# Gate products of the merge inside the last HGRN tiles, and a new order of steps in two stages of a hybrid decoder layer

### What is the reference?

```python
xn = rmsnorm(x, g_pre_mix)
(hg_q, hg_f, hg_i, hg_gate, gdn_qkv, gdn_z, gdn_a, gdn_b, mem_q, gates) = _split_in(xn @ w_in)
f = lb + (1.0 - lb) * jax.nn.sigmoid(hg_f.astype(F32))
logf = jnp.log(f)
hk = 1.0 - f
...
o_hg = (rmsnorm(o_hg, g_hg_out.reshape(HG_HEADS, HG_DV))
        * jax.nn.silu(hg_gate.astype(F32)).reshape(B, T, HG_HEADS, HG_DV))
...
g_hg, g_gdn, g_mem = jnp.split(jax.nn.sigmoid(gates), N_BRANCH, axis=-1)
merged = g_hg * (o_hg @ w_br_hg) + g_gdn * (o_gdn @ w_br_gdn) + g_mem * (o_mem @ w_br_mem)
h = x + rmsnorm(merged @ w_out, g_post_mix)
```

### Which lines change?

1. All times of both stages are new numbers, which gives a new order. In the mix stage the samples' HGRN steps (A8) now come ahead of all steps of K; the B steps come earlier against the others; ve comes later. In the GDN stage the changes of order are few; the sample window's streams get shifts of their own (`sample_L` and so on).
2. The eight loads of whg are split into a stream W: four are issued after the sample's last convolution products, when only the lower half of whg's place is free, and four where all eight stood.
3. A new stream x in the mix stage makes the first `EARLY` = 5 gate products of the merge on PE, with banks of the mix stage, and their tanh on ACT, among the steps of the last two B tiles. Tanh 2 to 4 get buffers of their own, over the HGRN buffers of windows that are done. The loads for it become a step w at the same place in POOL's order.
4. Four more gate products (5 to 8) follow the last step of the mix stage on PE; branch 0 comes after them, and from then on gates run up to nine ahead.

```diff
 TIMES = {
     "period": 28.0,
-    "A": (0.0, 2.0, 6.0, 8.0, 10.0, 12.0, 14.0, 17.5, 21.0, 24.5),
-    "B": (1.0, 4.0, 10.2, 10.5, 12.5, 14.5),
-    "M": (0.0, 2.5, 5.0, 6.4, 8.9, 11.4),
-    "M_at": 4.5,
+    "A": (0.0, 2.3, 5.8, 9.9, 12.5, 13.9, 17.4, 19.9, 23.2, 24.4),
+    "B": (0.1, 3.1, 8.3, 8.7, 11.6, 13.6),
+    "M": (0.1, 3.4, 4.7, 7.1, 9.2, 11.7),
+    "M_at": 4.6,
     "M_pitch": 14.6,
-    "A8": (0.0, 1.2, 3.2, 5.2, 7.2, 9.2, 11.2, 13.2, 15.2, 18.2),
-    "A8_at": -29.4,
-    "K": (-0.2, 3.4, 8.4, 12.4, 16.4),
-    "K_at": -27.0,
...
+    "A8": (-24.6, -23.4, -15.5, -14.7, -11.5, -11.4, -10.6, -10.2, -8.9, -8.4),
+    "A8_at": -31.4,
+    "K": (-6.0, -0.9, 6.5, 8.9, 10.4),
+    "K_at": -25.6,
...
-    "ve": (-0.8,),
-    "ve_at": 220.0,
...
+    "ve": (-0.9,),
+    "ve_at": 223.6,
+    "x": (7.7, 9.5),
+    "x_at": 230.2,
+    "x_pitch": 2.4,
+    "w": (5.1,),
+    "w_at": 220.0,
 }
...
     "B": (-91.6, -81.4),
-    "E": (-80.0, -69.2),
+    "E": (-81.7, -74.7),
+    "W": (495.1, 508.4),
...
+    "sample_E": -8.6,
...
-        def st_l(j):
-            if GW[j][4]:
-                e.wait_ge(g_pe, "qs", 8, 1, 1)
-                e.wait_ge(g_dve, "kn", 8)
-                for k in range(8):
-                    e.dma(whg[:, k, :], w_hg[:, k, :]).then_inc(*wb_ld[k].up("hgrn"))
-            yield
...
+        def st_w(_):
+            e.wait_ge(g_pe, "cv", 8, 5)
+            for k in range(4):
+                e.dma(whg[:, k, :], w_hg[:, k, :]).then_inc(*wb_ld[k].up("hgrn"))
+            yield
+            e.wait_ge(g_pe, "qs", 8, 1, 1)
+            e.wait_ge(g_dve, "kn", 8)
+            for k in range(4, 8):
+                e.dma(whg[:, k, :], w_hg[:, k, :]).then_inc(*wb_ld[k].up("hgrn"))
+            yield
...
+        def gx(n, s):
+            if s == 0:
+                gate_product(e, bank(("act", "x", n, 1), r_act, "th", n), n)
...
+        def gx(n, s):
+            if s == 1:
+                if n == 0:
+                    e.wait_ge(m_pe, "q", 15)
+                elif n == 2:
+                    e.wait_ge(h_pool, "kt", 7)
+                    e.wait_ge(h_dve, "qt", 7, 1)
+                gate_tanh(e, PS[mbk["th", n]], n)
...
+    def gate_product(e, ps, n):
+        fc, t0, W = MG[n // 3]
+        e.wait_ge(r_wg[fc % 3], fc)
+        for k in range(8):
+            m = e.mm(ps[:, 0:W], wg[fc % 3][:, k, n % 3, :], xnT[:, k, t0:t0 + W], start=(k == 0), stop=(k == 7))
+        m.then_inc(*r_pe.up("g", n))
...
+    def gate_tanh(e, ps, n):
+        W = MG[n // 3][2]
+        e.wait_ge(r_pe, "g", n)
+        e.act(th_of(n)[:, 0:W], ps[:, 0:W], AF.Tanh, scale=0.5).then_inc(*r_act.up("th", n))
...
-        for n in range(3 * len(MG) + 2):
-            if n < 3 * len(MG):
-                gate(n)
-            if n >= 2:
-                branch(n - 2)
+        for n in range(EARLY, EARLY + 4):
+            gate(n)
+        for n in range(3 * len(MG)):
+            if EARLY + 4 <= n + 2 < 3 * len(MG):
+                gate(n + 2)
+            branch(n)
...
-                if n > 1:
-                    e.wait_ge(r_dve, "st", n - 2)
-                e.act(mgth[n % 2][:, 0:W], PS[MA[n % 4]][:, 0:W], AF.Tanh, scale=0.5).then_inc(*r_act.up("th", n))
+                if n >= EARLY:
+                    e.wait_ge(r_dve, "st", n - 2 if n >= EARLY + 2 else n % 2)
+                    gate_tanh(e, PS[MA[n % 4]], n)
```

More of the change, by code:

```diff
@@ L281 @@
     "G_pitch": 6.6,
-    "H": (0.0, 3.5),
+    "H": (0.1, 3.6),
     "H_at": 68.0,
-    "H_pitch": 6.5,
-    "k": (0.0, 3.1),
-    "k_at": 124.6,
+    "H_pitch": 6.6,
+    "k": (0.0, 3.4),
+    "k_at": 128.0,
     "k_pitch": 5.5,
-    "v": (2.5,),
-    "v_at": 186.4,
+    "v": (0.9,),
+    "v_at": 187.1,
     "v_pitch": 3.9,
[L291 to L295, removed]
-    "h_at": 67.0,
[L297 to L300, removed]
-    "ve": (-0.8,),
-    "ve_at": 220.0,
+    "g": (-3.7,),
+    "g_at": 2.5,
+    "ge": (-12.1, 7.0, 9.1, 13.8),
+    "ge_at": 53.2,
+    "h": (-0.2,),
+    "h_at": 67.0,
+    "he": (6.1, 9.3, 10.0, 11.8),
+    "he_at": 116.7,
+    "m": (-3.8, 2.8, 4.3, 5.2),
+    "m_at": 174.1,
+    "ve": (-0.9,),
[5 more added lines that the diff above has]
+    "w_at": 220.0,
 }
@@ L305 @@
     "pe": {},
-    "act": {'B': {1: 1.9, 2: 1.4, 4: 0.1, 0: 0.6, 5: 0.1}, 'M': {4: 0.5}, 'k': {1: 1.7}, 'G': {0: 0.2}},
+    "act": {'B': {1: 1.9, 2: 1.4, 4: 0.1, 0: 0.6, 5: 0.3}, 'M': {4: 0.5}, 'G': {0: 0.2}},
     "dve": {'A': {3: 0.9}},
-    "pool": {'B': {3: 0.7}, 'k': {1: 2.6}},
+    "pool": {'B': {3: 0.7}, 'k': {1: 2.6, 0: 1.2}, 'A': {4: 3.2}},
 }
@@ L311 @@
     "period": 66.0,
[L312 to L316, removed]
-    "B": (-91.6, -81.4),
-    "E": (-80.0, -69.2),
+    "L": (0.0, 5.9, 11.8, 15.8, 19.9, 31.2, 32.5, 36.9, 42.5, 47.2, 54.9, 57.2, 67.1),
+    "R": (67.5, 72.1, 79.8, 92.1, 98.6, 117.3, 123.1, 130.9),
+    "G": (-63.0, -57.6, -50.2),
+    "A": (-72.7, -66.4, -64.4, -62.1, -54.8, -50.8, -50.7, -50.0, -46.7, -35.9, -30.6, -26.8, -21.2),
+    "P": (-19.8, -15.4, -10.8, 0.6),
+    "B": (-91.6, -81.4),
+    "E": (-81.7, -74.7),
+    "W": (495.1, 508.4),
+    "sample_L": 1.1,
+    "sample_R": 1.1,
+    "sample_G": 0.5,
+    "sample_A": -0.2,
+    "sample_P": 0.2,
+    "sample_B": -0.2,
+    "sample_E": -8.6,
     "N": (-5.5, -0.5, 2.9, 6.2, 7.9),
@@ L323 @@
     "N2_pitch": 9.1,
-    "C": (-118.0, -103.1, -74.4, -41.1),
+    "C": (-118.0, -102.2, -76.8, -41.0),
 }
 GLAGS = {
[4 rows of a table removed]
[4 rows of a table added]
 }
@@ L704, in gdn_order @@
                 for s, t in enumerate(GTIMES[stream]):
-                    steps.append((GTIMES["period"] * j + t, len(steps), (stream, j, s)))
+                    at = GTIMES["period"] * j + t + (GTIMES["sample_" + stream] if j == GLAST else 0.0)
+                    steps.append((at, len(steps), (stream, j, s)))
+        for s, t in enumerate(GTIMES["W"]):
+            steps.append((t, len(steps), ("W", 0, s)))
         for ti in range(NX.ntiles):
@@ L1650, in build_program @@
     s_c = [sig("sample_cache_loaded%d" % i, 16) for i in range(2)]
+    EARLY = 5
     def mix_order():
@@ L1673, in mix_order @@
                     put(TIMES[stream + "_at"] + TIMES[stream + "_pitch"] * u + t, stream, u, s)
-        for stream in ("g", "ge", "h", "he", "m", "ve"):
+        for n in range(EARLY):
+            for s, t in enumerate(TIMES["x"]):
+                put(TIMES["x_at"] + TIMES["x_pitch"] * n + t, "x", n, s)
+        for stream in ("g", "ge", "h", "he", "m", "ve", "w"):
             for s, t in enumerate(TIMES[stream]):
@@ L2438, in pool_mix, with wl @@
         e.wait_ge(s_pool, "DM0")
-        run_mix(e, "pool", {"A": ha, "g": gi, "G": gu, "H": hu, "he": he, "k": mk, "v": mv})
-        pool_merge_weights(e)
+        def wl(_, s):
+            pool_merge_weights(e)
+        run_mix(e, "pool", {"A": ha, "g": gi, "G": gu, "H": hu, "he": he, "k": mk, "v": mv, "w": wl})
     def sp_mix(e):
@@ L2475, in build_program @@
     mgth = [A.new("mgth%d" % i, [128, 512], F32) for i in range(2)]
+    mgth_early = [A.at("mgthe%d" % i, [128, 512], F32, OFF_MRG + 4224 + 2048 * i) for i in range(3)]
+    A.off = OFF_MERGE_TH + 4096
     mgacc = A.new("mgacc", [128, 512], F32)
@@ L2490, in build_program, with th_of @@
     r_wg = [sig("gate_weights_loaded%d" % i, 16) for i in range(3)]
+    def gate_product(e, ps, n):
[8 more added lines that the diff above has]
+        e.act(th_of(n)[:, 0:W], ps[:, 0:W], AF.Tanh, scale=0.5).then_inc(*r_act.up("th", n))
+    def th_of(n):
+        return mgth_early[n - 2] if 2 <= n < EARLY else mgth[n % 2]
     def pe_merge(e):
         def gate(n):
-            fc, t0, W = MG[n // 3]
-            ps = PS[MA[n % 4]]
             e.wait_ge(*turn(e, MA[n % 4], r_act, "th", n))
[L2497 to L2500, removed]
+            gate_product(e, PS[MA[n % 4]], n)
         def branch(n):
@@ L2544, in dve_merge @@
                     dst = mgterm
-                e.stt(dst[:, 0:W], mgth[n % 2][:, 0:W], 1.0, PS[MB[n % 4]][:, 0:W], ALU.add, ALU.mult).then_inc(*r_dve.up("st", n))
+                e.stt(dst[:, 0:W], th_of(n)[:, 0:W], 1.0, PS[MB[n % 4]][:, 0:W], ALU.add, ALU.mult).then_inc(*r_dve.up("st", n))
     def load_gates(e, fc):
```

15 lines of the change are left out of this document (7 added, 8 removed), and 8 rows, old and new, of the table GLAGS.

### Where does the old version spend its time?

The page is one execution under the profiler, slowest core; times in us unless marked ns, Lnnn a source line. Parts: engine busy times, 40 slices in busy tenths (PEclk is TensorE's granted clock), DMA queues, the critical chain, the costliest instruction groups (busy, mean ns, idle before and its releaser), DMA issues.

```text
span 1634.6 us, 29672 instructions; the slowest of 8 cores (1614.0 to 1634.6 us)
## 1 busy us (share of the span) xinstructions
PE 1426.9 (87%) x12327; PEld 879.4 (54%) x12438; DVE 786.4 (48%) x1248; ACT 695.3 (43%) x1344; POOL 548.1 (34%) x582
## 2 busy tenths in 40 slices
PE   3678888887569888888699999999999999999996
PEld 2467767666447667666444444445444444444542
DVE  4676666556427778565622222248532332323421
ACT  2786666566535556666522222256212112112221
POOL 4434555544424233212133333357322112112102
PEclk9789999898779878998699999999999999999998
DMA  8426656541776343423651111033751432423311
GB/s 178 111 85 80 102 87 88 76 67 28 134 145 166 93 117 117 78 40 66 109 111 32 27 27 27 14 114 112 245 194 72 149 114 100 150 98 109 137 52 46
DMA packets 44886, 159.21 MB, mean 97 GB/s; under 512 B 6444, under 2 KB 7696, under 8 KB 43664
## 3 DMA queue, kind: packets, MB, share of 16 engines
q0 software_dynamic: 31296, 110.49, 32.2%
q1 hardware_dynamic: 13456, 46.82, 8.3%
HBM read 191.34 MB, written 36.36 MB: 139 GB/s over the span
## 4 chain that ended last, share of the span: by engine, by line
PE 71%; DVE 10%; ACT 9%; DMA 4%; issue 3%; POOL 2%; POOLq 0%; DVEq 0%; ACTq 0%; SPq 0%
PE psum L106 69%; PE psum L111 2%; ACT L116 2%; ACT glnv L116 1%; DMA wkv<-w_mem_kv 1%; DMA wfi<-w_ffn_in_h 1%; DVE hS L121 1%; ACT mP L116 1%; DVE hth L158 1%; ACT hln L116 1%; ACT gth L116 1%; DVE xs L127 1%; DVE gGT L158 1%; DMA new_gdn_p<-gS 0%; DMA decay_h<-gGT 0%
## 5 line engine op out<-in xcount | busy, mean ns | idle before, releaser
L106 PE MATMUL psum<-hnT,wfi 128*128 128x512 bf16 (+1 forms) x1727 | 313.6, 341 | 5.0 <-DMA wfi<-w_ffn_in_h 3.4
L106 PEld LDWEIGHTS psum<-hnT,wfi 128*128 128x128 bf16 x1760 | 147.8, 98 | 169.2 <-DMA wfi<-w_ffn_in_h 4.2
L106 PE MATMUL psum<-xnT,wgate 128*128 128x512 bf16 (+1 forms) x937 | 190.2, 345 | 1.2
L116 ACT ACTIVATE fth<-psum 128x512 f32<-128x512 f32 x110 | 57.5, 523 | 235.3 <-PE psum L106 229.2
L116 ACT ACTIVATE mgth<-psum 128x512 f32<-128x512 f32 (+1 forms) x120 | 62.0, 522 | 197.7 <-DVE mgterm L133 116.5
L133 DVE SCALAR_TENSOR_TENSOR fs<-fth,psum 128x512 f32<-128x512 f32 x110 | 65.4, 594 | 143.4 <-ACT fth L116 142.6
L106 PEld LDWEIGHTS psum<-xnT,wgate 128*128 128x128 bf16 x960 | 83.2, 99 | 93.3 <-issue 3.6
L106 PE MATMUL psum<-wfoa,actT 128*128 128x512 bf16 (+1 forms) x566 | 129.7, 379 | 0.6
L101 POOL DMA_DIRECT2D wfi<-w_ffn_in_h x88 | 47.1, 536 | 234.4 <-PE psum L106 230.4
L106 PE MATMUL psum<-xnT,whg 128*128 128x256 bf16 (+1 forms) x864 | 101.3, 277 | 0.0
L133 DVE SCALAR_TENSOR_TENSOR mgterm<-mgth,psum 128x512 f32<-128x512 f32 (+1 forms) x80 | 47.5, 594 | 110.8 <-PE psum L106 94.4
(11 more groups left out here) (333 smaller groups left out, 2762.6 us busy)
## 6 DMA issues: line engine op xcount, KB each, us to landing
wfi<-w_ffn_in_h POOLq DMA_DIRECT2D x88, 512.0 KB, 3.6
w_ffn_in_h<-w_ffn_in POOLq DMA_DIRECT2D x22, 512.0 KB, 15.2
xt<-x_prompt SPq DMA_DIRECT2D x16, 512.0 KB, 4.5
oxt<-x_prompt SPq DMA_DIRECT2D x16, 512.0 KB, 3.9
y_prompt<-fyt SPq DMA_DIRECT2D x16, 512.0 KB, 2.6
wgate<-w_in_gates POOLq DMA_DIRECT2D x8, 768.0 KB, 7.1
w_ffn_out_h<-w_ffn_out POOLq DMA_DIRECT2D x22, 256.0 KB, 16.2
wfoa<-w_ffn_out_h POOLq DMA_DIRECT2D x17, 256.0 KB, 3.8
```

Of the source, the lines that this page charges most:

```text
L106: return self.go(self.h.matmul(out, lhsT=lhsT, rhs=rhs, start=start, stop=stop))
L116: return self.go(self.h.activation(out=out, in_=in_, func=func, **kw))
```

### How long did it take before?

| | |
|---|---|
| time, median of 3 runs | 1636.61 us (1635.6 to 1637.88) |
| the profiled execution's own time | 1636.47 us |
| span of its slowest core (first to last instruction) | 1634.6 us |
| spans of all cores | 1614.0 to 1634.6 us |
| PE busy | 1426.9 us, 87% of the span |
| ACT busy | 695.3 us, 43% |
| DVE busy | 786.4 us, 48% |
| POOL busy | 548.1 us, 34% |

### What was expected?

PE work was taken to bound the merge, waits and a reduced clock the recurrence stage and tail; 3.2 + 5.0 + 1.1 + 3.5 = 12.8 us off 1636.47 gave 1623.7 us, range 1610 to 1640.

### Did it help?

The kernel now needs 1.0% less time.

The changed kernel takes 1619.92 us (median of 4 runs, 1618.96 to 1621.38) against 1636.27 us for the kernel before (4 runs): a ratio of 0.9899, 95% interval 0.9882 to 0.9917, so 16.4 us faster; the forecast was 1623.7, range 1610 to 1640. The profiled execution took 1620.79 us, with a span of 1619.3 us on core 1.

The account below looks back on a forecast made before the run.

Parts of the forecast that it names:

- Rival (b): Recurrence (mix) stage: ACT hides every table load, so the new order gains 11.4 us; 1617.3 us in all, chance 0.24.
- Part 1: Hand-over from the GDN stage: whg in two halves, sample's HGRN steps ahead of the memory steps; gain 3.2 us.
- So wkv is issued 1.3 us sooner: Hand-over: the state store no longer shares DMA engines with whg, so its 1.3 us wait beyond DVE goes.
- The signs named for this part: Hand-over: whg's last landing near 437, wkv's first issue near 442, PE on wkv near 465, A0.0 near 479.7.
- Part 2: Order inside the recurrence stage: A.4 and A.5 between B.4 and B.0, net gain 5.0 us; later ve, 1.1 us.
- A8.9's 1.1: Hand-over: the sample's q products, 1.10 us of PE behind wkv, move ahead of the wait into idle time.
- the cover: Recurrence stage: two gate products of 1.9 us cover each of PE's waits for hATm and hln; 11.4 us can go.
- by that share five of the eight are paid: 6.4 us: Recurrence stage: of eight table loads behind A.5's tanh, ahead of the softmax exponentials, five cost PE time, 6.4 us.
- Rival (c): Recurrence stage: ACT becomes the bound between A.5 and M.3, all 16 loads paid; slower, 1649.2 us, chance 0.13.
- seven paid loads: Recurrence stage: the slower case decides from seven paid table loads on, 9.0 us against 7.8.
- Part 3: Tail and merge: nine gate products before branch 0 instead of three, 10.4 us less behind it, 6.9 later; gain 3.5.
- The wait for t1: Tail: gate 6 needs PSUM bank 4, held until DVE's t1, delayed by a table load; PE waits 2 us.

Follow-up runs that it names:

- e10: Changed kernel with all eight whg loads issued together again, the new GDN order kept: 1617.45 us.
- e6: Changed kernel with the memory steps ahead of the sample's HGRN steps again, A8.9 back behind the wait for wkv: 1619.74 us.
- e5: Changed kernel with gate products A.4 and A.5 set ahead of B.4 again, the rest of the new order kept: 1633.05 us.
- e4: Changed kernel with the Ln of every B.4 turned into a Copy that needs no table, so the output norm is wrong: 1614.39 us.
- e9: Changed kernel with 16 unread one-column Ln ahead of the tanh of A.3 and A.5, meant to add 32 table loads: 1652.89 us.
- e1: Changed kernel with the GDN stage of the kernel before and all eight whg loads together: 1618.18 us.
- e3: Kernel before with only the new times and lags of the mix stage: 1618.99 us.
- e2: Changed kernel without the early gates (EARLY = 0, the merge of the kernel before): 1622.04 us.

### Why was the prediction right, and where it was not?

The time came out 3.8 us under the forecast and inside its range, because errors of opposite sign met: the hand-over and the early gates gave less, the mix order more. That is luck in part. Rival (b), at 1617.3 us, was nearer than the forecast, and the range up to 1640 also held the time of no change.

**Part 1, forecast 3.2 us: the step "So wkv is issued 1.3 us sooner" failed.** The 1.3 us of waiting for the store were read on one core. In that same execution four of the eight cores did not wait for the store at all, as POOL's timeline of core 2 before shows:

```profile
429.35 2.20 POOL L101 DMA_DIRECT2D wkv<-w_mem_kv  x4 [2.07 <-DVE gzsgS L127]
```

From the start of the last ogdnT to wkv's issue, the mean over eight cores was 4.77 us there (5.06 over the three kernels with that GDN stage) and is 4.55 after: 0.2 to 0.5 us, not 1.3. By e10 the new GDN order gives even this, not the halves. wkv's way from first issue to PE took 22.3 us in the mean of the three kernels, and 20.6 to 22.8 in those with the new stage; A8.9 gave 0.3 at most (e6). The signs named for this part (wkv's first issue near 442, PE on it near 465) can't be read off: the cores of after spread from 432.0 to 451.0 and from 451.1 to 471.8. The start on wkv is 0.9 us sooner in the mean of ten executions (459.7 against 460.6), with means that spread over several us: not told apart from nothing.

**Part 2, forecast 5.0 and 1.1 us (and A8.9's 1.1 in part 1): the cover was right, the price of the loads was not.** The forecast let A.4 and A.5 cover 11.4 us; e5 takes back 11.3, net of the loads that it saves. The failed step is "by that share five of the eight are paid: 6.4 us": the loads cost 1.4 to 1.7 (e4). That is rival (b)'s mechanism, and its price for the stretch, 11.4 + 1.1 + 1.1 = 13.6, lies 1.2 to 1.5 us above the measured 12.1 to 12.4, about what the loads cost. The share of tiles in which PE waits for mP was no measure of how many loads are paid: mP's waits fell, from 15.4 to 12.5 us, while the loads doubled.

**Rival (c) did not come, but its mechanism exists.** Its point, seven paid loads, was not reached with 15 more loads in the stretch; with 30 on top some 85% of the added work is paid (e9). ACT's timeline of after, in one window, shows a place without margin. From the state copy to the Ln of A.6 one instruction follows the other with no idle time, 10.8 us with three loads among them:

```profile
607.96 0.63 ACT L116 ACTIVATE hSbf<-hS 128x512 bf16<-128x512 f32 x1 [0.62 <-DVE hS L121]
608.50 0.58 ACT L116 ACTIVATE hth<-psum 128x512 f32<-128x512 f32 x1
609.10 1.28 ACT L116 ACT_TABLE_LOAD   x1
610.39 0.60 ACT L116 ACTIVATE hln<-psum 128x512 f32<-128x512 f32 x1
611.02 0.63 ACT L116 ACTIVATE hln<-hln 128x512 f32<-128x512 f32 x1
611.67 1.28 ACT L116 ACT_TABLE_LOAD   x1
612.96 0.60 ACT L116 ACTIVATE hthg<-psum 128x512 f32<-128x512 f32 x1
...
616.44 1.02 ACT L116 ACTIVATE mPT<-psum 128x1024 bf16<-128x1024 bf16 x1
617.48 1.28 ACT L116 ACT_TABLE_LOAD   x1
618.78 1.06 ACT L116 ACTIVATE hth<-hkk 128x1024 f32<-128x1024 f32 x1
```

Whether the added loads of e9 are paid for their place (ahead of A.3 and A.5) or for their number was not tried apart.

**Part 3, forecast 3.5 us (10.4 less 6.9): right in kind, 1 us too large.** The tail grew by 6.9 us against the new order without early gates, as forecast, but not as forecast in its parts. The wait for t1 is the 2 us expected (2.06). x1 runs at full clock, not at half, which saves 1.7; the gates behind the wait run partly at half clock, which I had not seen, and this cost the same 1.7. The other term was mis-sized: the merge gave 9.4 instead of 10.4 us, as the seven branch products without gates are not absorbed quite (0.74 us at gate 15). So part 3 gave 2.5 us. wgate was no danger: POOL issued it 10.5 us ahead of x0, and PE did not wait for it.

What the columns show, 12.1 + 0.6 + 2.5 = 15.2 us, lies inside the interval of the measured gain (13.6 to 19.3 us by the ratio). The 0.9 us of the hand-over would bring it to 16.1, but is not shown.

### What carries over to other kernels?

A table load, or any added work on an engine that is not the bound, costs what it lengthens of a stretch that someone waits for: look in the timeline for idle time on that engine in just that stretch, not at its share of the stage, and know that once the idle time there is used up the next load is paid in full. When a row is taken from the slowest core, read the same row on the others before it becomes a term of a sum; and compare stage by stage over all cores where the total hangs on which core is last. An order that runs one stage's products into another should also turn the PSUM banks so that no product takes the bank that is freed last.

### What did the runs show of the hardware?

- A wait of PE can cost about twice its length. Behind 2.06 us of waiting the mean granted clock fell to 0.69 and 0.78, and 24 matmuls took 7.04 us, on 47 of 48 cores; on one core, and behind 1.57 and 0.63 us on all, it stayed at 1.00, and they took 5.35. The Trainium skill, "TensorE: Matmul & The Clock Gate", section "HAM oscillation — how this bites in real kernels", describes a like pattern, a DMA wait of some 3 to 5 us between groups of products after which the next group starts slowly; here one wait of 2.06 us was enough on most cores.
- A table load does not wait for the data of the function that needs it. At 492.82 us after, the load follows the copy ahead of it at once, and the tanh behind it then still waits 0.69 us for PE. All 32 loads between wkv and B14.4 begin within 0.1 us of the end of the instruction ahead. That is how a load hides.
- The store of 256 KB of state took 5.0 to 9.0 us from issue to landing while whg was under way (before, e1, e3), and 2.0 to 2.2 us after, where at most the last of whg's eight loads still was.
- The cores of one execution, with the same instructions, start on wkv up to 23 us apart (443.8 to 467.0 us in e2). The cause was not looked for.
